# A layer kernel whose first RMS norm is rebuilt: token tiles in places of their own, the root per token by ScalarE, the conditioning in column groups

**Trace summary.** How to read it: one execution, slowest core, us unless ns; L and a number is a source line. 1 busy time by engine, 2 the same in 40 slices (tenths; PEclk the granted TensorE clock), 3 DMA queues, 4 the chain that set the end, 5 groups by cost and what they waited for, 6 DMA issues and landing times.

```text
span 2714.9 us, 37116 instructions
## 1 busy us (share of the span) xinstructions
PE 2508.3 (92%) x14178; PEld 2345.9 (86%) x14178; DVE 1237.8 (46%) x2190; ACT 676.9 (25%) x824; POOL 1223.2 (45%) x611
## 2 busy tenths in 40 slices
PE   7798979999999997968789999999799999999998
PEld 7698858999999996946344999998699999999998
DVE  1421259999999995154667112211521222222212
ACT  2222463222444234212545100001401100100110
POOL 2532201222988564810222455555644544554552
PEclk7799989999999999965899999999899999999999
DMA  7112202332232232123100457441011111111112
GB/s 273 34 51 61 92 27 70 116 116 86 96 96 85 91 96 93 55 67 100 32 16 5 146 179 244 142 150 39 24 48 36 47 50 38 39 50 43 38 43 86
DMA packets 241682, 217.22 MB, mean 80 GB/s; under 512 B 10529, under 2 KB 220547, under 8 KB 241341
## 3 DMA queue, kind: packets, MB, share of 16 engines
q1 hardware_dynamic: 205780, 127.29, 15.8%
q10 hardware_dynamic: 35817, 88.84, 9.5%
HBM read 163.90 MB, written 52.20 MB: 80 GB/s over the span
## 4 chain that ended last, share of the span: by engine, by line
PE 62%; issue 20%; DVE 7%; POOL 7%; ACT 2%; DMA 1%; SPq 0%; POOLq 0%; DVEq 0%; ACTq 0%
PE acc L1683 52%; PE acc L1977 2%; POOL st L625 1%; POOL wlo L580 1%; PE acc L1651 1%; DVE mx L1535 1%; POOL whi L535 1%; PE acc L1928 1%; PE acc L1695 1%; PE acc L1952 1%; POOL wlo L590 1%; PE acc L1923 1%; DVE st L1531 1%; DVE probs L1531 1%; DMA x1T<-xT_d 0%
## 5 line engine op out<-in xcount | busy, mean ns | idle before, releaser
L1683 PE MATMUL acc<-xa,whi 128*128 128x364 f32 x4176 | 1045.4, 332 | 11.6 <-ACT zT L915 5.4
L1683 PEld LDWEIGHTS acc<-xa,whi 128*128 128x128 f32 x4176 | 747.4, 190 | 20.1 <-issue 17.7
L1683 PE MATMUL acc<-xa,wlo 128*128 128x364 f32 x2088 | 690.4, 331 | 0.0
L1683 PE MATMUL acc<-xb,whi 128*128 128x364 f32 x2160 | 534.9, 329 | 2.7 <-POOL wlo L538 2.7
L535 POOL TENSOR_TENSOR whi<-raw,one 128x1024 fp32r<-128x1024 f32 (+2 forms) x153 | 241.4, 1577 | 514.2 <-PE acc L1683 510.2
L1683 PEld LDWEIGHTS acc<-xa,wlo 128*128 128x128 f32 x2088 | 396.8, 190 | 0.0
L1683 PE MATMUL acc<-xf,whi 128*128 128x364 f32 x1536 | 382.1, 330 | 6.3 <-issue 6.3
L1683 PEld LDWEIGHTS acc<-xb,whi 128*128 128x128 f32 x2160 | 383.1, 188 | 3.0 <-POOL wlo L538 3.0
L1683 PE MATMUL acc<-xb,wlo 128*128 128x364 f32 x1080 | 354.8, 328 | 0.0
L538 POOL TENSOR_TENSOR wlo<-raw,whi 128x1024 fp32r<-128x1024 f32 (+2 forms) x153 | 313.6, 2050 | 12.0
L1683 PEld LDWEIGHTS acc<-xf,whi 128*128 128x128 f32 x1536 | 273.0, 189 | 6.6 <-issue 6.6
(11 more groups left out here) (273 smaller groups left out, 2809.7 us busy)
## 6 DMA issues: line engine op xcount, KB each, us to landing
raw<-in_w_in_dram SPq DMA_DIRECT2D x72, 512.0 KB, 4.1
wmod<-in_w_ada_dram SPq DMA_DIRECT2D x32, 512.0 KB, 4.4
raw<-in_w_dram SPq DMA_DIRECT2D x32, 512.0 KB, 4.1
raw<-in_w_dram SPq DMA_DIRECT2D x64, 256.0 KB, 2.7
gate_d<-st ACTq DMA_DIRECT2D x24, 546.0 KB, 2.8
st<-gate_d ACTq DMA_DIRECT2D x24, 546.0 KB, 4.9
m_d<-st ACTq DMA_DIRECT2D x16, 546.0 KB, 3.6
st<-m_d ACTq DMA_DIRECT2D x16, 546.0 KB, 5.9
```

What stands on the lines that cost most here:

```text
L1683: last = nc.tensor.matmul(acc[0:m, s, c, 0:CW], w[:, s, k, 0:m], x[:, half, k, CW * c:CW * (c + 1)], start=(k == 0 and p == 0), stop=(k == ...
```

**Timings so far.**

| what | value |
|---|---|
| median of three runs | 2717.55 us (2717.16 to 2717.63) |
| the profiled execution, its own time | 2716.72 us |
| its span | 2714.9 us |
| TensorE busy in the span | 2508.3 us, 92% |
| VectorE, ScalarE, GpSimd busy | 1237.8, 676.9, 1223.2 us |
| TensorE busy in 0 to 10, 10 to 20, 20 to 30 us | 0, 3.64, 8.13 us |
| granted TensorE clock, 0 to 20 us | 1.00 |
| granted TensorE clock, 20 to 30 us | 0.94 |
| granted TensorE clock, 30 to 70 and 80 to 100 us | 0.50 |
| granted TensorE clock, 70 to 80 us | 0.67 |
| granted TensorE clock, 100 to 110, 110 to 130 us | 0.97, 1.00 |
| transfers in 30 to 40, 50 to 60 us | 394, 439 GB/s |

**Task.**

```python
mod = jax.nn.silu(c) @ W['w_ada'] + W['b_ada']                 # c: one vector for prompt, one for sample
sh1, sc1, g1, sh2, sc2, g2 = jnp.split(mod[:, None, :], 6, axis=-1)
h = rms_norm(x, W['g_norm1']) * (1 + sc1) + sh1                # x * rsqrt(mean(x*x) + eps) * g
a_in, b_in, q, k, v, qi, ki, wi, gl = split_cols(h @ W['w_in'])
...
x = x + g1 * (m @ W['w_o'])
h2 = rms_norm(x, W['g_norm2']) * (1 + sc2) + sh2
f = jnp.square(jax.nn.relu(h2 @ W['w_1'] + W['b_1'])) @ W['w_2'] + W['b_2']
x = x + g2 * f
```

**Modification.** Parameters are loaded from ScalarE's queue and tokens from SyncE's. The nine token tiles get nine places and load first, in six transfers, then the first two weight tiles, then `w_ada`. VectorE alone moves the transposed tiles, all eight channel blocks of one tile in one instruction, from two alternating pairs of PSUM banks. ScalarE squares each token tile with a sum per token, and takes the root on 128x9 values; VectorE spreads it to a diagonal form and three matmuls broadcast it over the partitions. The conditioning for the first norm is computed with `cpad` stationary and `w_ada` moving in four column groups, in four parts of four 128-channel columns each, two ahead of the first product and two within it. VectorE multiplies by the root out of place, ScalarE applies gain and shift and rounds, GpSimd subtracts. The waits of the rest are renumbered.

```diff
...
+        x_mid = put("x_mid", [P, 4, D], offset=o_b)
...
+        x_end = put("x_end", [P, 2, D], offset=o_kt)
...
+        def x_tile(t):
+            return (st[:, t, 0:D] if t < 3 else x_mid[:, t - 3, :] if t < 7 else x_end[:, t - 7, :])[0:rows(t)]
+        def x_landed(eng, t):
+            eng.wait_ge(x_ld[(t + 1) // 2], 32 if t > 6 else 16)
+        def flip_banks(t):
+            return aux[:, 0:2, :] if t % 2 == 0 else acc[:, 0, 0:2, :]
...
-            sp.dma_start(st[0:CONV_W, 3, 0:D], w_dw[0]).then_inc(par_ld, 16)
-            def load_x(t):
-                if t >= 3:
-                    sp.wait_ge(x_tr, 2 * (t - 3) + 2)
-                sp.dma_start(stage(t % 3, D, rows(t)), x_rows[t]).then_inc(x_ld[t % 3], 16)
-            for t in range(3):
-                load_x(t)
-            for s in range(ADA1):
-                sp.dma_start(wada[:, s], v_ada[:, :, 2 * P * s:2 * P * (s + 1)]).then_inc(ada_ld[s], 16)
-                if s < TT - 2:
-                    load_x(s + 3)
+            sp.dma_start(x_tile(0), x_rows[0]).then_inc(x_ld[0], 16)
+            for i, to in enumerate((st[:, 1:3, 0:D], x_mid[:, 0:2, :], x_mid[:, 2:4, :])):
+                rows_of = x_prompt[0, P * (2 * i + 1):P * (2 * i + 3), :]
+                sp.dma_start(to, rows_of.rearrange("(t p) d -> p t d", p=P)).then_inc(x_ld[i + 1], 16)
+            for t in (7, 8):
+                sp.dma_start(x_tile(t), x_rows[t]).then_inc(x_ld[4], 16)
             def load_w(n, src, s, m=P, k=KT):
                 wait(sp, w_split, n - 1)
...
             load_w(N_KI, win[:, :, C_KI:C_KI + KIW], 0, KIW)
             load_w(N_QI, win[:, :, C_QI:C_QI + P], N_QI % 2)
-            sp.wait_ge(x_eva, TT + 1)
+            for q in range(ADA1 // 2):
+                for s in (q, ADA1 // 2 + q):
+                    sp.dma_start(wada[:, s], v_ada[:, :, 2 * P * s:2 * P * (s + 1)]).then_inc(ada_ld[s], 16)
...
-            pool.wait_ge(x_tr, 2 * (TT + 1))
-            nc.gpsimd.memset(stage(2), 0.0).then_inc(sq_add, 1)
-            for k in range(KT):
-                pool.wait_ge(sq_ok, k + 1)
-                pool.wait_ge(sq_add, k + 1)
-                nc.gpsimd.tensor_tensor(stage(2), stage(2), stage(k % 2), ALU.add).then_inc(sq_add, 1)
+            pool.sem_inc(sq_add, KT + 1)
+            pool.wait_ge(ones_ok, 4)
...
+            act.dma_start(st[0:CONV_W, 3, 0:D], w_dw[0]).then_inc(par_ld, 16)
             act.wait_ge(par_ok, 3)
             nc.scalar.activation(cT[:, :, :], mod_b[:, MODS:MODS + 2 * KT].rearrange("p (g k) -> p g k", g=2),
                                  ACT.Silu).then_inc(par_ok, 1)
+            act.wait_ge(ones_ok, 4)
             for t in range(TT + 1):
-                act.wait_ge(x_tr, 2 * t + 1)
-                r = rows(t)
-                nc.scalar.activation(xT[:, 0:4, P * t:P * t + r],
-                                     aux[:, 0, 0:4 * r].rearrange("p (k n) -> p k n", k=4), ACT.Copy).then_inc(x_eva, 1)
-            def root_and_hi(x, first):
-                nc.scalar.activation(chunks(stage(2)), product(1), ACT.Ln, bias=eps[:, 0:1]).then_inc(rt_ln, 1)
-                act.wait_ge(rt_ln, first // KT + 1)
-                nc.scalar.activation(stage(3), stage(2), ACT.Exp, scale=-0.5).then_inc(rt_ok, 1)
-                for k in range(KT):
-                    act.wait_ge(h_ok, first + k + 1)
-                    nc.scalar.activation(x[:, 0, k, :], stage(1 + 3 * (k % 2)), ACT.Copy).then_inc(h_hi, 1)
-            act.wait_ge(x_evd, TT + 1)
-            act.wait_ge(x_eva, TT + 1)
-            act.wait_ge(ones_ok, 4)
-            act.wait_ge(x_ld[0], 16 * 3)
-            act.wait_ge(x_ld[1], 16 * 3)
-            for k in range(KT):
-                wait(act, sq_add, k)
-                nc.scalar.activation(stage(k % 2), xT[:, k, :], ACT.Square).then_inc(sq_ok, 1)
-            act.wait_ge(sq_mm, 1)
-            root_and_hi(xa, 0)
+                x_landed(act, t)
+                wait(act, sq_ok, t)
+                ins = nc.scalar.activation(acc[0:rows(t), 1, 0:2, :].rearrange("p c n -> p (c n)"), x_tile(t), ACT.Square,
+                                           accum_out=ssq[0:rows(t), t:t + 1])
+                ins.then_inc(rt_ln if t == TT else sq_ok, 1)
+            act.wait_ge(rt_ln, 1)
+            nc.scalar.activation(rsd[:, :], ssq[:, :], ACT.Ln, bias=eps[:, 0:1], scale=1.0 / D).then_inc(rt_ln, 1)
+            act.wait_ge(rt_ln, 2)
+            nc.scalar.activation(rsd[:, :], rsd[:, :], ACT.Exp, scale=-0.5).then_inc(rt_ok, 1)
+            def partial_sums(q):
+                for s in range(2):
+                    act.wait_ge(ada_mm, 4 * q + s + 1)
+                    nc.scalar.activation(msb1[:, s, :], aux[:, s, 0:2 * P], ACT.Copy).then_inc(mod_cp, 1)
+            def shifted(k):
+                h = 1 + 3 * (k % 2)
+                act.wait_ge(xn_ok, k + 1)
+                act.wait_ge(mod_ok, 2 * (k // 2) + 2)
+                if k > 1:
+                    act.wait_ge(h_lo, k - 1)
+                for g, (a, b) in enumerate(((0, SEQ), (SEQ, NT))):
+                    ins = nc.scalar.activation(st[:, h, a:b], st[:, 2 * (k % 2), a:b], ACT.Identity,
+                                               bias=mod[:, g, M_SH1 + k:M_SH1 + k + 1], scale=gain1[:, g, k:k + 1])
+                ins.then_inc(h_ok, 1)
+                act.wait_ge(h_ok, k + 1)
+                nc.scalar.activation(xa[:, 0, k, :], stage(h), ACT.Copy).then_inc(h_hi, 1)
+            partial_sums(0)
+            partial_sums(1)
+            for q in range(ADA1 // 2):
+                for k in (2 * q, 2 * q + 1):
+                    shifted(k)
+                if q + 2 < ADA1 // 2:
+                    partial_sums(q + 2)
...
-            for t in range(TT + 1):
-                dve.wait_ge(x_tr, 2 * t + 2)
-                r = rows(t)
-                nc.vector.tensor_copy(xT[:, 4:8, P * t:P * t + r],
-                                      aux[:, 1, 0:4 * r].rearrange("p (k n) -> p k n", k=4)).then_inc(x_evd, 1)
+            def flipped(t):
+                dve.wait_ge(x_tr, t + 1)
+                n = 4 * rows(t)
+                nc.vector.tensor_copy(xT[:, :, P * t:P * t + rows(t)].rearrange("p (h k) n -> p h k n", h=2),
+                                      flip_banks(t)[:, :, 0:n].rearrange("p h (k n) -> p h k n", k=4)).then_inc(x_evd, 1)
+            for t in range(4):
+                flipped(t)
             dve.wait_ge(ones_ok, 4)
             own.mark(nc.vector.reduce_sum(sel[:, :], ident[:, :].rearrange("p (j c) -> p c j", j=4)[:, 0:2, :], AX_X))
             own.mark(nc.vector.memset(cpad[:, :, :], 0.0))
...
             dve.wait_ge(par_ok, 4)
             own.mark(nc.vector.tensor_copy(cpad[:, :, 0:2], cT[:, :, :].rearrange("p g k -> p k g")))
             own.mark(nc.vector.tensor_scalar(mean_h[:, :], one[:, 0:1].broadcast_to([P, P]), 1.0 / DH, None, ALU.mult))
-            dve.wait_ge(xs_d, 16)
+            for t in range(4, TT):
+                flipped(t)
             dve.wait_ge(rt_ok, 1)
-            for k in range(KT):
-                own.mark(nc.vector.tensor_tensor(xT[:, k, :], xT[:, k, :], stage(3), ALU.mult))
+            nc.vector.scalar_tensor_tensor(st[:, 3, :].rearrange("p (t c) -> p t c", t=TT + 1),
+                                           rsd[:, :].unsqueeze(2).broadcast_to([P, TT + 1, P]), float(D),
+                                           ident[:, :].unsqueeze(1).broadcast_to([P, TT + 1, P]),
+                                           ALU.mult, ALU.mult).then_inc(rt_fine, 1)
+            flipped(TT)
+            def conditioning(q):
+                dve.wait_ge(ada_mm, 4 * q + 4)
+                for s, at in ((0, M_SH1 + 2 * q), (1, M_SC1 + 2 * q)):
+                    ins = nc.vector.tensor_tensor(mod[:, :, at:at + 2], flat(aux[:, s, 2 * P:2 * P + 4], 2).rearrange("p m g -> p g m"),
+                                                  mod_b[:, at:at + 2].unsqueeze(1).broadcast_to([P, 2, 2]), ALU.add)
+                ins.then_inc(mod_ok, 1)
+                dve.wait_ge(mod_ok, 2 * q + 1)
+                nc.vector.scalar_tensor_tensor(gain1[:, :, 2 * q:2 * q + 2], mod[:, :, at:at + 2], 1.0,
+                                               par[:, R_GN1 + 2 * q:R_GN1 + 2 * q + 2].unsqueeze(1).broadcast_to([P, 2, 2]),
+                                               ALU.add, ALU.mult).then_inc(mod_ok, 1)
+            def scaled(k):
+                if k > 1:
+                    dve.wait_ge(h_ok, k - 1)
+                nc.vector.tensor_tensor(stage(2 * (k % 2)), xT[:, k, :], acc[:, 1, :, :].rearrange("p c n -> p (c n)")[:, 0:NT],
+                                        ALU.mult).then_inc(xn_ok, 1)
+            dve.wait_ge(x_evd, TT + 1)
+            dve.wait_ge(sq_mm, 1)
+            scaled(0)
+            scaled(1)
+            for q in range(ADA1 // 2):
+                conditioning(q)
+                if q:
+                    scaled(2 * q)
+                    scaled(2 * q + 1)
```

(124 more changed lines are left out.)

**Outcome.** Faster: a run takes 1.1% less time than it did.

The changed kernel takes 2688.98 us (median of 4; 2686.85 to 2689.67) where the kernel before takes 2717.59 us (median of 4): 28.6 us less. The ratio is 0.9885, with a 95% interval of 0.9873 to 0.9897. The ratios given here are estimates from all the runs; they differ from the quotient of the medians beside them (0.9895 here, inside the same interval) by up to 0.0013. The profiled executions have spans of 2687.5 and 2714.9 us. TensorE is busy for 2475.3 us of the span, 33 us less than before, and the mean granted clock goes from 0.941 to 0.948.

A forecast was written before the change was run, and what follows sets the result against it. The chain of waits ahead of the first product was the bound: broadcast at 40, two parts 46, first low part 51, tiles to 71, two 7 us waits, product near 87 instead of 119.88, 33 us gained: 2685 us, range 2671 to 2701.

The forecast's parts named there:

- What bounds the stretch: Start of the kernel: a chain of waits, not TensorE's peak, holds the first product to 119.88 us; savings come off the end.
- Transposes near 18 us: TensorE's token transposes at the start: they still begin near 18 us, since the parameters land no sooner.
- 17.5 us for 72 transposes: Token transposes at the start: 3.88 us for 16 gives 17.5 us for 72, with the last tile moved near 37.
- Two parts near 46 us: Conditioning ahead of the first product: about 3 us a part with copies and folds, two parts done at 46 us.
- Eight tiles and two stops: Gain and shift into the first product: eight tiles at 2.7 us, plus 7 us for each conditioning part within it.
- The way to the other side: First products on TensorE: clock stays at 0.50, four products cost 48 us more, giving 2732 us; chance of slower 0.03.

**Why the prediction was right, and where its terms were off.**

**The outcome.** The prediction was 2685 us within 2671 to 2701, faster with a chance of 0.95; measured were 2688.98 us. It expected the first product to end near 87 us in place of 119.88; it ended at 89.53.

**The main cause.** Ahead of the first product two strands ran side by side and ended close together: the conditioning on TensorE (256 instructions with `w_ada` stationary, 50.0 us busy, done at 86.35 us) and the root through GpSimd (additions until 70.86 us, then mean, root and a block of scaling until 89.48 us). The change shortens both, and the stretch from the last moved token tile to the first low part falls from 46.10 to 14.33 us, by 31.77. Each is necessary. With the conditioning alone put back into its old form in the changed kernel the time was 1.0017 times that of before, and the first product ended at 127.09 us. With the root alone put back it was 0.9980 times, with the first product's end at 116.60. In the kernel before, column groups for the conditioning alone gave 0.9996 (117.24 us), the root per token alone 1.0002 (119.39 us); neither interval excludes 1. In the last the scaling was over at 77.33 us and VectorE waited 10.89 us for the conditioning. Shortened alone in the kernel before, the conditioning is worth 2.64 us at the first product and the root 0.49; put back in the changed kernel, they cost 37.56 and 27.07, together more than the gain, so these are not shares of it. No run shortened both strands and left the rest as it was, so it is not shown that they suffice. Some 8 of the 31.77 us are argued from the traces to be the block of scaling (9.74 us), of which only the first of eight is left ahead of the first gain and shift. The last token tile is moved 8.63 us sooner than before; column groups alone brought it 2.96 us forward, and no run shows what the loads gave. From the first low part to the end of the product it took 10.05 us longer, for ScalarE's stops.

**What bounds the stretch.** The prediction said that nothing runs TensorE at its peak there, and that all later products stand behind the first one, so that what is saved comes off the end. That held nearly: of 30.35 us at the first product 27.4 are left in the span. At the first square of the second norm the lead was 29.87 us (1809.83 and 1779.96), at the start of the run of residual additions in the MLP 28.1 (1990.3 and 1962.2). What took the last 2 to 3 us wasn't tried.

**Transposes near 18 us, "since the parameters land no sooner".** This step failed: it let the parameters land no sooner and did not ask whether they land later. They did: TensorE's first transpose waited until 21.22 us where it had waited until 15.56, because the token loads, now issued from the other queue at the same time, share the transfers. The last parameter load before, from the chain of waits (it is 6.46 14.62 in the changed kernel):

```profile
5.68 9.74 DMA st<-in_w_dw_dram
```

By the Trainium skill, "DMA: Bandwidth & Descriptors", section "Issuing engines are not separate DMA queues", transfers started by different engines end up on the same 16 DMA engines and interleave; the trace agrees, with the last parameter load taking 14.62 us to land where it took 9.74. The token transposes started near 23.7 us. With the parameters ahead of the tokens in one queue the first transpose started at 15.5 us again, but the first product ended only 1.76 us sooner. Of the 5.7 us, a token tile that landed at 22.95 us took back 1.1, a diagonal form that VectorE did beside GpSimd's work 1.5, and a piece of the product that ran at a granted clock of 0.50 in place of 0.69 another 1.3. So this step's error cost the kernel less than its size, by what stood behind it and not by any step of the prediction.

**17.5 us for 72 transposes.** The sum was near and the limit another, which is luck. TensorE was done with its transposes at 36.64 us, 12.9 us after 23.70, but the last tile was moved only at 40.00, 16.3 us after it. The chain runs through ScalarE's nine squares (1.24 us apart) and two table loads of 1.28 us to the root at 38.02, and through a diagonal form on VectorE of 1.37 us. The prediction had left out this path and put the last tile at 37 and the broadcast's end at 40; it was 43.25.

**Two parts near 46 us.** It gave 3 us a part, with copies by ScalarE and folds. A part took 3.0 us on TensorE (1.87 and 1.14) and 3.5 from part to part (43.24 to 46.75), as each waits for the gains of the one before. The first low part was expected at 51 and stood at 54.33 us, all of the 3.3 us from the steps ahead: from the broadcast's end on, 11 us were predicted and 11.1 measured.

**Eight tiles and two stops.** It put 2.7 us on a tile and 7 us on each of the two parts within the product. The 7 us came from no row, and the terms named add up to an end at 85 us, not 87 (51, then 20 for the tiles and 14 for the stops): 2 us of the forecast have no source. ScalarE's idle times there were 6.96 and 5.50 us; with the copies, its stops from one rounding to the next gain and shift were 8.1 and 6.6 us. The product ended 35.2 us behind the first low part where the terms give 34 and the forecast 36. With all four parts ahead of the product these stops vanish and the product ends 7.56 us sooner, at 81.97 us. So this term was real, and the change paid it though it needn't: two more parts ahead cost 6.9 us, the two within it 14.7.

**The way to the other side.** The fear was that TensorE's clock, read as 0.50 from 30 to 100 us before (it was 0.67 from 70 to 80), stays at 0.50, for 48 us more. In the changed kernel the granted clock was 0.67 from 50 to 60 us, 0.79 to 0.84 from 60 to 90, and 1.00 from 90 us, so the second product ran at 2.4 GHz from its start (11.96 us, as before). It did not happen.

**What to carry to other kernels.**

Where two strands run side by side to nearly the same point, each alone can be worth almost nothing (2.64 and 0.49 us here), and the gain comes when both are short (31.8 us of the middle stretch, with the new order of the scaling): before judging one part of a change, read when the other strand ends. Work of one engine set into another's pipeline costs what the other engine idles for it, not its own length: two parts of 3 us within the product stopped ScalarE for 14.7 us, and moved ahead they cost 6.9. Small loads on a second queue are not ahead of the large ones beside them (14.62 us to land in place of 9.74). And a wait taken away is not yet a gain: of 5.7 us saved at the parameters 1.76 were left at the first product.

**What the runs showed of the hardware.**

With the root put back into its old form in the changed kernel, VectorE's scaling reads both operands from SBUF instead of one from PSUM, and GpSimd and VectorE then slow each other down. The timeline of that kernel:

```profile
74.34 1.29 DVE L1216 TENSOR_TENSOR st<-xT,st 128x1092 f32<-128x1092 f32 x1 [0.44 <-ACT st L759]
...
75.53 6.02 POOL L566 TENSOR_TENSOR xa<-st,xa 128x1092 fp32r<-128x1092 f32 x2 [15.94 <-ACT xa L763]
...
76.95 2.22 DVE L1216 TENSOR_TENSOR st<-xT,st 128x1092 f32<-128x1092 f32 x1 [1.31 <-ACT st L759]
```

VectorE needs 1.29 us where GpSimd is idle and 2.22 us where it starts within a GpSimd instruction; the two GpSimd instructions take 6.02 us in place of 5.13 in the changed kernel, where the same scaling beside them stays at 1.29. By the Trainium skill, "SBUF — State Buffer", section "Who interferes with whom", a VectorE instruction with two SBUF inputs contends with a GpSimd instruction that reads SBUF; the shared ports are an exclusive lock, and the order of issue decides which of the two is held up. The trace agrees to 0.2 us: VectorE's 2.22 us are 1.29 and most of the 1.09 us for which the first GpSimd instruction still ran. The kernel with the parameters ahead of the tokens shows it once more: VectorE's diagonal form, with both inputs in SBUF, starts at 33.50 us within a GpSimd instruction that ends at 35.16 and takes 2.88 us, where it takes 1.37 beside an idle GpSimd. In the chain of the kernel with the root put back, GpSimd's second subtraction of a pair then takes 3.42 us in place of 2.51, three times, which is 2.7 of the 3.4 us that the later start of the pipeline left open.

In the changed kernel a 128x256 fp32 matmul in four column groups lasts 385 ns, and 32 of them take 1.87 to 1.99 us together, about 60 ns each, at a granted clock of 0.97 to 1.00. With column groups alone in the kernel before, where the granted clock was 0.50 from 46 to 69 us, 16 of them take 1.86 us, 116 ns each. The old form follows the clock too: in the kernel before, 16 matmuls of two columns take 1.84 us at a granted clock of 1.00 (from 24.78 us) and 3.41 us at 0.50 (from 43.72 us). From these figures a conditioning part is estimated at 7.4 us in the old form and 3.0 in the new one at full clock, and at 13.6 and 5.6 at half clock. So a part of what the conditioning lost, from 50.0 us of busy time, is the clock at which it ran.
